# Down projection of a squared-ReLU MLP: VectorE adds products first and prepares weights four events later

**Trace summary.** The page is one execution under the profiler, slowest core; times in us unless marked ns, Lnnn a source line. Parts: engine busy times, 40 slices in busy tenths (PEclk is TensorE's granted clock), DMA queues, the critical chain, the costliest instruction groups (busy, mean ns, idle before and its releaser), DMA issues.

```text
span 1373.6 us, 31255 instructions
## 1 busy us (share of the span) xinstructions
PE 1336.9 (97%) x10947; PEld 1272.0 (93%) x10947; DVE 885.3 (64%) x1805; ACT 663.2 (48%) x1617; POOL 277.5 (20%) x469
## 2 busy tenths in 40 slices
PE   7999999999999999999999999999998998998988
PEld 7877888999999999999988989899998998998988
DVE  5775565356746657567465656555679778678587
ACT  5643333465656656556534555422244344353442
POOL 0510000355545545555400000000410000000000
PEclk9999999999999999999999999999999999999999
DMA  6033221565656655556454654333242423313321
GB/s 244 20 109 116 71 71 56 167 180 164 174 146 174 167 161 167 171 162 183 124 181 164 206 172 158 113 110 121 92 154 70 131 62 93 108 62 108 108 69 72
DMA packets 110645, 177.92 MB, mean 130 GB/s; under 512 B 13217, under 2 KB 84706, under 8 KB 108770
## 3 DMA queue, kind: packets, MB, share of 16 engines
q1 hardware_dynamic: 110498, 176.05, 41.7%
HBM read 163.98 MB, written 11.89 MB: 128 GB/s over the span
## 4 chain that ended last, share of the span: by engine, by line
PE 79%; DVE 4%; issue 3%; SPq 3%; ACT 1%; DMA 0%; POOL 0%; DVEq 0%; ACTq 0%; POOLq 0%
PE ps L1382 23%; PE ps L2594 13%; PE ps L1844 10%; PE ps L2617 9%; PE ps L1669 8%; PE ps L659 5%; PE ps L1408 2%; PE ps L725 1%; SPq L1001 1%; SPq L997 1%; DVE ff_sum L2536 1%; PE ps L745 1%; PE ps L1895 1%; PE ps L1884 1%; PE ps L1398 1%
## 5 line engine op out<-in xcount | busy, mean ns | idle before, releaser
L1382 PE MATMUL ps<-wq_hi,ct_hi 128*128 128x260 f32 x1024 | 301.4, 294 | 1.4 <-POOL ct_lo L1064 1.4
L1382 PE MATMUL ps<-wq_hi,ct_lo 128*128 128x260 f32 x1024 | 289.5, 283 | 0.0
L1382 PE MATMUL ps<-wq_lo,ct_hi 128*128 128x260 f32 x1024 | 289.3, 283 | 0.0
L1229 DVE TENSOR_REDUCE k_sums<-k_squares 128x8 f32<-128x512 f32 (+1 forms) x256 | 175.2, 685 | 173.9 <-ACT k_squares L1127 171.7
L1064 POOL TENSOR_TENSOR ct_lo<-ct_raw,ct_hi 128x256 fp32r<-128x256 f32 x256 | 188.9, 738 | 358.7 <-ACT ct_hi L1120 196.0
L1127 ACT ACTIVATE k_squares<-ps 128x512 f32<-128x512 f32 x256 | 153.3, 599 | 169.0 <-PE ps L1382 165.0
L1382 PEld LDWEIGHTS ps<-wq_hi,ct_hi 128*128 128x128 f32 x1024 | 193.2, 189 | 4.9 <-issue 3.8
L1382 PEld LDWEIGHTS ps<-wq_lo,ct_hi 128*128 128x128 f32 x1024 | 193.2, 189 | 0.0
L1382 PEld LDWEIGHTS ps<-wq_hi,ct_lo 128*128 128x128 f32 x1024 | 192.7, 188 | 0.0
L1844 PE MATMUL ps<-x_hi,ring_hi 128*128 128x260 f32 x384 | 113.2, 295 | 1.4 <-DVE gates L2073 1.4
L1844 PE MATMUL ps<-x_lo,ring_hi 128*128 128x260 f32 x384 | 108.5, 283 | 0.0
(11 more groups left out here) (369 smaller groups left out, 3466.5 us busy)
## 6 DMA issues: line engine op xcount, KB each, us to landing
ct_raw<-in_ct SPq DMA_DIRECT2D x256, 144.0 KB, 2.3
c_values<-in_c SPq DMA_DIRECT2D x256, 128.0 KB, 2.4
ring_raw<-in_wmain SPq DMA_DIRECT2D x40, 512.0 KB, 4.2
ring_raw<-in_up SPq DMA_DIRECT2D x16, 512.0 KB, 3.5
ff_raw<-in_up SPq DMA_DIRECT2D x16, 512.0 KB, 3.6
ring_raw<-in_down SPq DMA_DIRECT2D x16, 512.0 KB, 3.5
ff_raw<-in_down SPq DMA_DIRECT2D x16, 512.0 KB, 3.6
z_scratch<-z_staged SPq DMA_DIRECT2D x16, 268.0 KB, 4.5
```

Source lines behind the costliest of these rows:

```text
L1229: dve.tensor_reduce(to, k2[:, j].rearrange("p b h d -> p (b h) d"), AX.X, ALU.add).then_inc(red_done, 1)
L1382: mm = nc.tensor.matmul(k_ps[j % 2][:, f, 0:WQN], ch[:, j, r * P:(r + 1) * P], of_sequence(w, b)[:, r, f, :], start=(r == 0 and x == 0), s ...
```

**Old kernel.**

- time, median of 3 runs: 1375.34 us (1372.9 to 1376.7)
- profiled execution, time: 1375.58 us
- profiled execution, span: 1373.6 us
- TensorE busy: 1336.9 us, 97% of the span
- VectorE busy: 885.3 us, 64%
- ScalarE busy: 663.2 us, 48%
- granted clock of TensorE, mean: 0.994 of full speed

**Computes.**

```python
def finish_layer(h, o_ret, rg, o_mla, gr, gm, lp):
    ...
    h = h + (mixed @ lp['w_out']).astype(h.dtype)
    u = jax.nn.relu(rms_norm(h, lp['norm_ffn']) @ lp['w_up'])
    return h + ((u * u) @ lp['w_down']).astype(h.dtype)
```

**Patch.** After an up tile 0 to 6 VectorE goes on as before. From the last up tile of a chunk on, what followed the add of an event (the sum, the low part, and in the last chunk the final scaling) is kept back and done after the add of the fourth event behind it. At the end of a chunk everything kept back is done at once, and in the last step of the last chunk nothing is kept back. ScalarE, TensorE and the loads keep their program text; only the order of VectorE's instructions differs.

```diff
+ADDS_AHEAD = 4
+
+def _behind():
+    waiting, behind = [], []
+    for e in range(EVENTS):
+        c, j, d, x = place(e)
+        waiting.append(e)
+        if j is not None and j < UP_TILES - 1 or e % PER_CHUNK == PER_CHUNK - 1 or (c, d) == (CHUNKS - 1, STEPS_DOWN - 1):
+            ready, waiting = waiting, []
+        elif len(waiting) > ADDS_AHEAD:
+            ready, waiting = waiting[:1], waiting[1:]
+        else:
+            ready = []
+        behind.append(ready)
+    return behind
+
+BEHIND = _behind()
...
                 take_tile(c, j)
             else:
                 add(c, d, x)
-                if c == CHUNKS - 1 and x in (P2, P7, P3, P4):
-                    n = (P2, P7, P3, P4).index(x)
-                    if (d, x) == SCALED[0]:
+            for done in BEHIND[e]:
+                c0, j0, d0, x0 = place(done)
+                if c0 == CHUNKS - 1 and x0 in (P2, P7, P3, P4):
+                    n = (P2, P7, P3, P4).index(x0)
+                    if (d0, x0) == SCALED[0]:
                         dve.wait_ge(self.mean_done, 2)
-                    finish(d, n, *((2 * d, 0), (2 * d + 1, 1), (2 * d, 1), (2 * d + 1, 0))[n])
-            for n in REFILLED[e]:
-                c1, j1, d1, x1 = place(n)
-                if j1 is None and (d1, x1) in SUMS:
-                    block_sum(c1, *SUMS[d1, x1])
-                self.split_lo(dve, n)
+                    finish(d0, n, *((2 * d0, 0), (2 * d0 + 1, 1), (2 * d0, 1), (2 * d0 + 1, 0))[n])
+                for n in REFILLED[done]:
+                    c1, j1, d1, x1 = place(n)
+                    if j1 is None and (d1, x1) in SUMS:
+                        block_sum(c1, *SUMS[d1, x1])
+                    self.split_lo(dve, n)
```

**Outcome.** Change in run time: -1.3%.

The changed kernel takes 1356.54 us (median of 4 runs, 1355.98 to 1357.88) where the kernel before took 1374.12 us beside it: 17.6 us less, a ratio of 0.987 with an interval of 0.985 to 0.989. Run a second time on another chip it took 1354.28 us against 1374.61 us (0.986, 0.984 to 0.988), 20.3 us less.

What follows compares the result with a forecast made beforehand. TensorE was taken to set the pace in the MLP, pausing 15.0 us in down events; with 1.5 us left for the last chunk, 1375.3 - 13.5 = 1361.8 us. Predicted 1362 us, 1358 to 1369 in 8 of 10 cases.

Steps and rivals of the forecast that it cites:

- Reading the waits as adds: MLP down events: TensorE's 15.0 us of waits, booked on low parts, are really waits for VectorE's adds.
- The paces: Start of each down stage: at traced event times, first add ends about 0.7 us before TensorE wants it, fifth 0.2 us.
- 1.5 us were to stay: Last chunk: 1.5 us of the 15.0 us stays, since scalings lengthen VectorE's events there.
- the eight waits: TensorE's waits in the MLP's down events, two for each of four chunks, 15.0 us together.
- the 15.0 us of booked waits: MLP down events: nearly all of TensorE's 15.0 us in eight waits should go.
- 13.5 us won: Whole kernel: the gain taken off 1375.3 us, giving 1361.8 us.
- The way to the other side: MLP: later sums hold up ScalarE and loads, 0.3 us for each of 64 sums, giving 1381 us; slower 0.03.
- A rival explanation: Set up with the experiments: VectorE lost time waiting for ScalarE's high parts, 14.2 us in 31 waits; no chance given.

**Why the prediction was right on the cause and short on the size.**

**The main cause.** The change takes away two pauses of TensorE at the start of the down stage of each of four chunks. They arose because VectorE made weights for later events before it added products that TensorE's fifth and seventh down event wait for. With the new order the down stages of the four chunks (28 products of 12 matmuls each) became 3.9, 5.4, 5.4 and 5.2 us shorter, 20.0 in all, from one trace to the other; the median time fell by 17.6 us, and by 20.3 us in a second comparison. With the old order kept for the first six of these products in each chunk and the new one only behind them, TensorE's waits were 15.0 us again and the kernel took 1375.1 us against 1375.9 us before: nothing was won.

**Reading the waits as adds was right.** The profile booked the pauses on low parts of weights; the prediction held that the adds behind those low parts were what TensorE needed. In the second chunk of the old kernel's trace the first add ends at 1145.44 and the fifth at 1150.99 us, and TensorE goes on 0.1 us behind each, at 1145.54 and 1151.10. In the changed kernel low parts are made later still, 68.5 us of ScalarE's waiting is for sums, and the pauses are gone. With the last up tile's low parts and sum put back ahead of the first add, the first pause of each chunk came back, 1.04 us, and the second did not; the MLP then took 355.7 us in the trace, against 351.7 us, and the kernel 1358.1 us side by side, against 1354.3 us.

**The paces were right.** With the new order the first add was to end 0.7 us before TensorE needs it and the fifth 0.2 us; in the trace after they end about 0.9 and 0.3 us ahead. Of the pauses 1.5 us were to stay, in the last chunk. Waits of 1.7 us stand there now, but that this comes so near is partly luck: they are none of the eight waits that the prediction counted, and the old kernel had 0.8 us of waits on adds in that chunk, which it left out.

**The step that failed: taking the 15.0 us of booked waits as the whole price of the pauses.** From them the prediction forecast 13.5 us won; 17.6 us were. The price is short by two terms.

- The clock. Behind the pauses TensorE was granted half its clock, 1.2 GHz instead of 2.4, for about 3.4 us in three of four chunks, with matmuls 0.217 us apart instead of 0.12. That costs 1.5 us a chunk, the difference between the first chunk (3.9 us, clock 1.00) and the next two (5.4 us, clock 0.96). With the pauses of the old kernel filled with matmuls whose results nobody reads, and nothing else changed, the clock stayed at 1.00, each of the first three down stages took 44.5 us, and the kernel was 4.8 us faster (1371.1 against 1375.9 us). The prediction had no term for this, although the trace of the kernel before shows the granted clock of the down stages.
- The edges of a pause. A pause is booked from the modelled end of the last matmul. From start to start the second chunk's pauses were 1145.54 - 1144.21 = 1.33 us and 1151.10 - 1148.38 = 2.72 us; less 0.12 each for a normal step they cost 3.81 us, where 3.49 us was booked. A third, short halt late in the stage (0.30 us from start to start, before the matmul at 1181.64) is booked as no wait at all; it is gone too, another 0.18 us. Over four chunks, less the edges of the waits that are left, this comes to some 1.7 us.

So 14.1 us of booked waits (15.8 before, with those 0.8 us, and 1.7 after), about 1.7 us of edges and about 4.5 us of clock come to 20.3 us, against 20.0 in the traces. The medians do not fix the sum that closely: the kernel before alone took 1371.5 to 1378.8 us in 29 executions, the fastest at a mean granted clock of 0.995 and the slowest at 0.991.

**The way to the other side did not come about.** The prediction's strongest case for a slower kernel was that sums made four events later would hold up ScalarE and the loads until TensorE waited for weights. ScalarE's wait for sums did rise from 15.3 to 68.5 us, and in the MLP of the changed kernel TensorE's matmuls have no wait booked on weights; its weight loads show 1.2 us in two waits on low parts, in the last chunk, where the matmul beside one of them is booked on an add.

**A rival explanation fell.** VectorE also waits less for ScalarE's high parts now, 2.0 us where it was 14.2. But with one add ahead instead of four those waits were down to 4.1 us, and with the new order only behind the first six products of a chunk to 2.0 us, and in both the median time stayed within 0.1% of the old kernel's (1374.5 and 1375.1 against 1375.9 us).

**What to carry to other kernels.**

Where one in-order engine both empties PSUM for TensorE and prepares later operands, list for each of its instructions when TensorE needs it, and put the add with the near deadline ahead of the low part with the far one; removing the earlier of two pauses alone moved most of the wait to the next (with one add ahead in place of four, 3.12 us in place of 1.05 and 2.44). Look at the start of a stage, where a backlog meets the tightest order, not at the average: VectorE was 64% busy over the whole kernel. Price a pause of TensorE from start to start, and look at the granted clock of the stretch behind it.

**What was not expected of the hardware.**

Pauses of a few microseconds were enough to bring the clock down. Two pauses of 1.05 and 2.44 us within 7 us (3.45 us in the last chunk), or a single one of 3.12 us (3.47 in the last), were followed by the half clock in three of four chunks: in the old kernel, with one add ahead in place of four, and with the new order only behind the first six products, each time with another chunk spared (the first, the second, the third, at a granted clock of 1.00; 0.93 to 0.96 in the others). In the last chunk of the latter two the half clock lasted some 5 to 6 us. Pauses of 1.04 us, one in a chunk, with the last up tile's low parts put back ahead, were followed by none in four chunks. What spares a chunk stays open. That matmuls without use, put into the pauses, pay for themselves (4.8 us won with 108 of them) is a second surprise.

The busy share says little here: TensorE counted as 97% busy with 20 us to be had, and as 98% without. The Trainium skill says as much in "Trainium Kernel Development and Optimization", section "Performance Expectations": matmul busy time misleads since matmuls are pipelined. The two traces agree.
